# The second layer's feed-forward input as seven block products, and first out chunks split during the last pair

## The diff under test

The second layer's input product now uses the first layer's scheme with 512 tokens, so halves of 256 columns: the functions take the layer `l`. The first chunk stays plain; the other 21 become pairs of seven block products. The modulation groups 24 to 35 are placed in the opening and at every second pair, and the context norm's squares, scaling and low parts are spread over the pairs, with its root kept in `rstd`. Four chunks of hidden values go to memory and back. In both layers, the first two chunks of the out product's source are split into high and low parts around the last pair's last products.

```diff
-SPLIT_STAGES = ("even", "odd", "ffn_in1", "hg", "mla_low", "mla", *OUT)
+SPLIT_STAGES = ("even", "odd", "hg", "mla_low", "mla", *OUT)
...
-STORED = 16
+WIDTH, STORED, FIRST_ROWS, FFN_NORM = (T, LAT), (16, 4), (12, 24), (1, 3)
+FFN_AFTER = ("even_out", "odd_out")
...
-ROWS_AT = {2 * i + 1: 14 + i for i in range(10)}
+ROWS_AT = {2 * i + 1: 2 + i for i in range(10)}
...
-            stream_ffn()
+            stream_pairs(1)
...
+            def weight_low(l, p, j):
+
+                pool.wait_ge(sem("wi_high"), products_read(l, p, j))
                 if p in SUMS:
-                    pool.wait_ge(sem("wi_sum"), 4 * j - 4 + (2, 3, 3, 4)[SUMS.index(p)])
+                    pool.wait_ge(sem("wi_sum"), summed(l, {"P5": "P6", "P6": "P3"}.get(p, p), j))
                 high, low = weight_parts(p, j)
                 nc.gpsimd.tensor_tensor(low, weight_source(p, j), high.bitcast(F32), ALU.subtract).then_inc(sem("wi_low"), 1)
                 if p == "P4":
                     pool.drain()
                     pool.sem_inc(readA, 2)
 
...
+            def wi_products(l):
+
+                pool.wait_ge(readA, readA_after(FFN_AFTER[l], 1, RA - 1))
                 for n, (p, j) in enumerate(PRODUCTS):
-                    weight_low(p, j)
+                    weight_low(l, p, j)
                     if n == 3:
                         for c in range(4):
-                            token_sums(c)
+                            sums_made(l, c)
...
+                    if l and p == "P2" and j in (8, 12):
+                        pe.wait_ge(sem("wi_made"), made(l, "C12", j - 2))
+                        if j == 8:
+                            context_stats()
+                        else:
+                            context_spread()
+                    if l and (p, j) == ("P3", 8):
+                        pe.wait_ge(sem("inv_ready"), 5)
+                    if l and (p, j) == ("P3", 12):
+                        pe.wait_ge(sem("context_kept"), 1)
                     product(p, j).then_inc(sem("wi_read"), 1)
...
-            def ffn_in():
-                name = "ffn_in1"
-
-                def turn(g, opening):
-                    if opening:
-                        ada_rows(g + 24, 1)
-                    for s in range(RA):
-
-                        pe.wait_ge(sem("ffn_up_free" if s % 2 else "ffn_gate_free"), g * 2 + s // 2 + 1)
-                        if s == 0:
-                            continue
-                        if s == 1:
-                            for k in range(DC):
-                                if k == DC - 1 and not opening:
-                                    pe.wait_ge(sem("ffn_up_free"), g * 2 + 2)
-                                    pe.wait_ge(sem("ffn_gate_free"), g * 2 + 2)
-                                    ada_rows(g + 24, 1)
-                                split_product_A(name, g, 0, 0, LAT, 3, [k])
-                                split_product_A(name, g, 1, 2, LAT, 3, [k])
-                            continue
-                        if s == RA - 1:
-                            ada_fold(g + 24, 7, HALF)
-                        split_product_A(name, g, s, 2 * s, LAT, 3)
-
-                for g in range(COUNT[name][0]):
-                    turn(g, g == 0)
-                    if g == 2:
-                        context_stats()
-                    if g == 5:
-                        context_spread()
...
+                    if l and p == "P7":
+                        if j == 9:
+                            norm_root(4)
+                        if j == 12:
+                            act.wait_ge(sem("rstd_spread"), root_done(4))
+                            nc.scalar.activation(rstd[:, LAT:T], ps[:, 3, 0:CTX], ACT.Copy).then_inc(sem("context_kept"), 1)
+                        if 14 <= j < 14 + DC:
+                            shifted(4, j - 14)
                 fifth_copied(PAIRS - 1)
+                gate(PAIRS - 1, left, "C11")
+                name, src = f"ffn_out{l}", hidden_chunk(l)
+                act.wait_ge(sem("wi_made"), made(l, "right", STORED[l] + 1))
+                act.wait_ge(sem("wi_read"), products_read(l, "P3", PAIRS - 1))
+                out_high(name, 0, src)
+                gate(PAIRS - 1, right, "C12")
+                x_back(FFN_NORM[l])
+                out_high(name, 1, src)
...
+            def weight_sum(l, p, j):
 
                 gate, up = ringA[:, 2 * j % RA, :], ringA[:, (2 * j + 1) % RA, :]
                 a11, a12, a21, a22 = gate[:, 0:LAT], gate[:, LAT:D], up[:, 0:LAT], up[:, LAT:D]
                 n = PLACE[p, j]
                 if p == "P5":
-                    for landed, value in pair_landed(j):
+                    for landed, value in pair_landed(l, j):
                         dve.wait_ge(landed, value)
                 if n >= RB:
-                    dve.wait_ge(sem("wi_read"), n - RB + 1)
-                elif n < RA:
-                    dve.wait_ge(readA, readA_after("even_out", 1, n))
+                    dve.wait_ge(sem("wi_read"), slot_read(l, n))
                 in0, in1, op = {"P5": (a21, a22, ALU.add), "P6": (weight_source("P5", j), a11, ALU.subtract),
                                 "P3": (a12, weight_source("P6", j), ALU.subtract), "P7": (a11, a21, ALU.subtract)}[p]
                 if p in ("P6", "P3"):
                     dve.drain()
                 TT(weight_source(p, j), in0, in1, op).then_inc(sem("wi_sum"), 1)
...
+                def context(j):
+
+                    if 2 <= j < 6:
+                        context_squares((2 * j - 4, 2 * j - 3))
+                    if 13 <= j < 13 + DC:
+                        context_scaled(j - 13)
+                    if 14 <= j < 14 + DC:
+                        norm_low(4, j - 14)
...
                 for j in range(1, PAIRS):
                     if j > 1:
                         products(j - 1)
-                    weight_sum("P7", j)
+                    weight_sum(l, "P7", j)
                     corner(j)
                     if j in ROWS_AT:
-                        rows_added(ROWS_AT[j], 4 * (j % 2) + 3)
+                        rows_added(l, ROWS_AT[j], rows_bank(j))
+                    if l and j == 8:
+                        context_inverse()
                     partial(j)
                     upper(j)
                     if j + 1 < PAIRS:
-                        weight_sum("P5", j + 1)
+                        weight_sum(l, "P5", j + 1)
                     lower(j)
                     if j + 1 < PAIRS:
-                        weight_sum("P6", j + 1)
-                        weight_sum("P3", j + 1)
+                        weight_sum(l, "P6", j + 1)
+                        weight_sum(l, "P3", j + 1)
+                    if l:
+                        context(j)
+                name, src = f"ffn_out{l}", hidden_chunk(l)
+                dve.drain()
+                dve.sem_inc(sem("product_free"), 2)
+                out_low(name, 0, src)
                 products(PAIRS - 1)
                 dve.drain()
+                dve.sem_inc(sem("product_free"), 2)
                 dve.sem_inc(sem("source_ready"), 1)
-
-            def ffn_in():
-                name = "ffn_in1"
-                m, b = ada_places(24, 11, 4)
-
-                def turn(g):
-                    for j in range(2):
-                        dve.wait_ge(readA, readA_after(name, g, 2 * j + 1))
-                        dve.wait_ge(sem("ffn_gate_free"), g * 2 + j + 3)
-                        TT(one(hidden_g[:, :, :, 0:LAT], g, j), sg[:, j, 0:LAT], product_ps(4 * j + 2, LAT), ALU.mult)
-                        if j == 1:
-                            dve.wait_ge(sem("ada_sum"), g + 25)
-                            ada_mod(flat(m[:, bass.ds(g, 1), :]), flat(b[:, bass.ds(g, 1), :]), 7, HALF)
-                        dve.drain()
-                        dve.sem_inc(sem("ffn_up_free"), 1)
-
-                context_squares()
-                for g in range(COUNT[name][0]):
-                    turn(g)
-                    if g == 3:
-                        context_inverse()
-                    if g == 6:
-                        context_scaled()
-                    if g == 7:
-                        for c in range(DC):
-                            norm_low(4, c)
-                dve.sem_inc(sem("source_ready"), 1)
+                out_low(name, 1, src)
...
-            norm(3)
-            ffn_in()
-            residual("ffn_out1", MOD["g2", 1], LAT, 4, 5, lambda k: hidden[:, k, 0:LAT])
+            wi_norm(1)
+            wi_products(1)
+            residual("ffn_out1", MOD["g2", 1], LAT, 4, 5, hidden_chunk(1))
```

More of the change, by code:

```diff
@@ L235, in build, with token_sums, tokens_of @@
         rows = arena[:, FREE - 2 * LAT:FREE].rearrange("p (i n) -> p i n", i=2)
-        hidden_g = hidden.rearrange("p (g j) t -> p g j t", j=2)
         assert FREE - ADA >= HC * T + 3 * T + 2 * HALF
[L238 to L243, removed]
+        halves = [[slice(i * w // 2, (i + 1) * w // 2) for i in range(2)] for w in WIDTH]
```

(112 more changed lines are left out.)

352 lines of the change are left out of this document (162 added, 190 removed).

## The program it belongs to

```python
FFN_HIDDEN = ((8 * D_MODEL + 3 * 256 - 1) // (3 * 256)) * 256
...
def modulate(x, g, shift, scale):
    return rmsnorm(x, g) * (1 + scale) + shift
...
def swiglu(h, w_in, w_out):
    g, u = jnp.split(h @ w_in, 2, axis=-1)
    return (jax.nn.silu(g) * u) @ w_out
...
        h = h + g2 * swiglu(modulate(h, norm2_g[l], sh2, sc2), ffn_w_in[l], ffn_w_out[l])
        if need_ctx:
            hc = hc + cg1 * yc
            hc = hc + cg2 * swiglu(modulate(hc, norm2_g[l], csh2, csc2), ffn_w_in[l], ffn_w_out[l])
```

## The kernel as it stood

| what | before |
|---|---|
| median of 3 runs | 3430.53 us (3430.43 to 3435.1) |
| the profiled execution: its time, its span | 3432.8 us, 3431.0 us |
| busy share of the span: PE, PEld, DVE, ACT, POOL | 95%, 83%, 60%, 37%, 33% |
| first layer's seven-product stage (L1098), PE | 469.2 to 809.8 us |
| second layer's plain input product (L809), chunks done (L2900) | 1340.8 to 1588.7 us |
| PE busy, 1345 to 1440 us | 95.00 of 95.00 us |
| POOL busy, 1345 to 1440 us | 64.53 us |
| chain that ended last | PE 68%, DVE 14%, POOL 4%, ACT 3% |

### Profiler output for the unedited kernel

One profiled execution on the slowest core, in us unless ns is written; L12 is line 12 of the kernel. 1 busy time (PEld: TensorE's weight loads), 2 busy tenths in 40 slices (PEclk: granted clock), 3 DMA queues, 4 the chain that ended last, 5 costly groups with the idle time before them and its releaser, 6 DMA issues.

```text
span 3431.0 us, 53879 instructions
## 1 busy us (share of the span) xinstructions
PE 3252.6 (95%) x21096; PEld 2860.8 (83%) x21096; DVE 2044.6 (60%) x3136; ACT 1259.9 (37%) x2098; POOL 1119.4 (33%) x909
## 2 busy tenths in 40 slices
PE   6998989999998988999999999999999998999998
PEld 5776879999986656777799999999999697788876
DVE  4445564445345664024758787887878764566666
ACT  3444253332223451011244434343343233455542
POOL 3331565557544126677800000000000061212225
PEclk8999999999999999999999999999999997999999
DMA  6222244434211024454321111111111321111122
GB/s 264 87 86 111 80 157 158 170 125 178 81 61 38 26 79 166 160 183 165 105 74 49 55 51 46 56 49 44 44 44 32 116 63 62 37 49 37 49 68 80
DMA packets 85482, 307.62 MB, mean 90 GB/s; under 512 B 8480, under 2 KB 10528, under 8 KB 84256
## 3 DMA queue, kind: packets, MB, share of 16 engines
q1 hardware_dynamic: 78544, 286.89, 24.9%
q10 hardware_dynamic: 6736, 17.83, 1.4%
HBM read 281.61 MB, written 23.07 MB: 89 GB/s over the span
## 4 chain that ended last, share of the span: by engine, by line
PE 68%; DVE 14%; issue 5%; DVEq 4%; POOL 4%; ACT 3%; POOLq 2%; DMA 1%; SPq 0%; ACTq 0%
PE ps L809 18%; PE ps L942 13%; PE ps L1098 9%; PE ps L1682 4%; PE ps L1720 2%; DVE arena L3125 2%; POOL ringA_r L665 2%; DVEq L3116 2%; POOLq L663 2%; DVE arena L3115 2%; DVE rstd L3131 2%; PE ps L918 2%; DVE arena L3121 1%; PE ps L1331 1%; DVE arena L3112 1%
## 5 line engine op out<-in xcount | busy, mean ns | idle before, releaser
L662 POOL TENSOR_TENSOR ringB_r<-ringA,consts 128x1024 fp32r<-128x1024 f32 (+1 forms) x226 | 320.5, 1432 | 1547.2 <-DVE arena L3200 1023.5
L809 PE MATMUL ps<-x_r,ringA_r 128*128 128x384 f32 (+1 forms) x1912 | 555.9, 355 | 3.3 <-DVE rstd L3131 2.4
L809 PE MATMUL ps<-x_r,ringB_r 128*128 128x384 f32 (+1 forms) x1912 | 542.4, 348 | 9.7 <-DVE a_r L2577 9.0
L665 POOL TENSOR_TENSOR ringA_r<-ringA,ringB_r 128x1024 fp32r<-128x1024 f32 (+1 forms) x226 | 391.8, 1748 | 21.3 <-issue 0.4
L809 PEld LDWEIGHTS ps<-x_r,ringB_r 128*128 128x128 f32 x1912 | 349.5, 188 | 33.8 <-POOL ringA_r L665 8.7
L809 PE MATMUL ps<-a_r,ringA_r 128*128 128x384 f32 x1472 | 374.2, 335 | 0.0
L809 PEld LDWEIGHTS ps<-x_r,ringA_r 128*128 128x128 f32 x1912 | 338.5, 189 | 30.5 <-DVE rstd L3131 6.0
L942 PE MATMUL ps<-a_r,ringB_r 128*128 128x384 f32 (+1 forms) x1376 | 339.0, 355 | 23.0 <-DVE a_r L2689 13.0
L942 PEld LDWEIGHTS ps<-a_r,ringB_r 128*128 128x128 f32 x1376 | 249.9, 190 | 44.3 <-DVE a_r L2689 21.0
L2689 DVE TENSOR_TENSOR a_r<-arena,a_r 128x768 fp32r<-128x768 f32 (+1 forms) x120 | 180.1, 1539 | 165.3 <-ACT a_r L2123 164.9
L809 PEld LDWEIGHTS ps<-a_r,ringA_r 128*128 128x128 f32 x1472 | 266.0, 188 | 0.0
(11 more groups left out here) (427 smaller groups left out, 6755.5 us busy)
## 6 DMA issues: line engine op xcount, KB each, us to landing
ringA<-streamA SPq DMA_DIRECT2D x232, 512.0 KB, 3.6
arena<-streamC SPq DMA_DIRECT2D x136, 512.0 KB, 6.3
ringB<-streamB SPq DMA_DIRECT2D x100, 512.0 KB, 3.6
x_scratch<-x ACTq DMA_DIRECT2D x8, 1024.0 KB, 6.7
x<-x_in SPq DMA_DIRECT2D x2, 3072.0 KB, 11.8
hid_scratch<-arena SPq DMA_DIRECT2D x16, 384.0 KB, 4.3
arena<-hid_scratch SPq DMA_DIRECT2D x1, 6144.0 KB, 22.3
x<-x_scratch SPq DMA_DIRECT2D x3, 2048.0 KB, 10.0
```

What stands on the lines that cost most here:

```text
L662: nc.gpsimd.tensor_tensor(high_r[:, high_slot, t], ring[:, slot, t], ones[:, 0:1].broadcast_to([P, n]), ALU.mult)
L665: last = nc.gpsimd.tensor_tensor(ring_r[:, slot, t], ring[:, slot, t], high_r[:, high_slot, t].bitcast(F32), ALU.subtract)
L809: mm = nc.tensor.matmul(ps[:, bank + half, 0:tn], wk, src[:, k, t], start=k == 0 and i == 0, stop=k == DC - 1 and i == 2)
```

## Expected

VectorE and GpSimd, excluding one another on SBUF-only operations, were to bound the pairs, with in-order waits and context norm work on top. 3430.5 + 17 (pairs) + 7 (opening) - 8 (ends) = 3446.5; predicted 3446 us, range 3427 to 3466.

## Timing with the edit

The edit cost 0.9% of the run time.

| | before | after |
|---|---|---|
| median | 3430.61 us | 3462.59 us (3462.05 to 3463.28) |
| ratio | | 1.009, 95% interval 1.0073 to 1.0108 |
| the profiled execution: its time, its span | 3432.8 us, 3431.0 us | 3462.18 us, 3460.4 us |
| second layer, first product to first matmul of the out product | 275.2 us (1318.12 to 1593.36) | 301.0 us (1325.47 to 1626.47) |
| the same stage, one chunk or pair | 11.80 us (mean of 21 intervals) | 13.17 us (mean of 20 intervals) |

A forecast was written before the change was run, and what follows sets the result against it.

The forecast's parts named there:

- TensorE's own saving: Second layer's input product: TensorE needs 11.1 us a pair against 11.8 before, 0.7 us less, 15 us in all.
- VectorE and GpSimd exclude one another: Second layer's pairs: SBUF-only operations of both engines cannot overlap, so a pair holds them 11.5 us, over TensorE's 11.1.
- what comes on top: Second layer's pairs: in-order waits and the context norm's vector work raise a pair to 12.6 us, 17 us more in all.
- The opening: Second layer's opening: adds some 7 us, from waits and a low clock like those in the first layer's opening.
- The ends: Out product starts, both layers: splitting first chunks early takes most of a 4.8 us wait away in each, 8 us back.

## Afterwards

### Why the prediction had the direction right and the size half

**The main cause.** The prediction had 16 us more than before, the measured time is 32.0 us more. The change put the context norm's vector operations (the squares of eight chunks with their additions, eight scalings, eight low parts) between the pairs of the second layer's input product. VectorE runs them in order, ahead of the corner sum (the one that the product P6 needs), for which TensorE waits, and each of them may first have to wait until a low part of GpSimd ends. With all of them left out and everything else of the change kept (ScalarE's copies of the context read other values), the kernel took 3431.84 us, 1.0001 of before (0.9992 to 1.0011): they account for 31 of the 32 us. For the squares it is not the arithmetic that does it: cut to 2 of 256 columns, they still took 1.11 us at the median where an undisturbed one takes 0.15, and their pairs still took 14.4 us on average, for 15.8 with all columns. With the same operations moved behind the corner sum the kernel took 3446.87 us, so about half of the loss is their place in the order: the eight pairs with scalings and low parts fell from 13.3 to 11.4 us, the same as without that work, and most of what stayed is in the four with squares, 56 us where they take 47 without the squares. In the kernel before, the same squares ran at the start of the stage, from 1328.0 to 1340.6 us, with VectorE otherwise idle. Three of them or of their additions took 1.96 to 2.46 us beside GpSimd's operations there, and it cost nothing: TensorE was busy for 257.31 of 258.00 us from 1330 to 1588 us.

**TensorE's own saving was right and small.** The prediction had 9.9 us of products (its own factors, 84 x 0.12, give 10.1) and 1.2 us of modulation rows in a pair, 11.1 against 11.8 us before. In the changed kernel one product of 12 matmuls takes 1.38 us (1385.04 to 1386.42), seven 9.7 us, and pairs without rows that nothing disturbs take 10.6 us, with rows 12.3. Without the context operations TensorE was busy for 223.4 of 231.0 us, 11.17 us a pair.

**That VectorE and GpSimd exclude one another was right; that this sets the pair at 11.5 us is not shown.** The prediction summed 7 x 1.29 + 4 x 0.55 + 0.3 = 11.5 us of exclusive time a pair, more than TensorE's 11.1. Without the context operations the mean of 20 intervals is 11.55 us, but the agreement proves little. Seven of these intervals took 10.65 to 10.73 us, under the sum, and those with modulation rows, which are TensorE's work, 12.3. By that trace GpSimd's operations and VectorE's without a PSUM operand together cover 219.9 of the 231.0 us (11.0 a pair), TensorE's 223.4 (11.17 a pair): both are nearly full, and TensorE's own work with 0.38 us of idle time gives the 11.55 as well. That the engines do exclude one another shows barest with the squares cut to 2 columns. The Trainium skill has the same rule in "SBUF — State Buffer", section "SBUF: two separate sides": the shared pair of ports "is an **exclusive lock**, not a bandwidth split", taken by a VectorE operation with two SBUF inputs or a GpSimd one for its whole length; this case's traces agree, with 0.15 us turned into 1.11.

**The step that failed is the size of what comes on top, 12.6 us a pair.** The prediction gave 1.1 us to in-order waits and to the context norm's vector work together and treated the latter as one more item of the sum. Measured, the pairs took 13.17 us. With the seven products and no context operations TensorE was idle for 0.38 us a pair, and the context operations cost 1.6 us a pair, 32.5 us over the 20 (13.17 against 11.55), half of it in the four pairs with squares and half in the last eight. They are four operations in a row in some pairs and none in others, so an average per pair hides that a chain of 0.41 + 1.37 + 1.34 + 0.43 us stands ahead of the very result that TensorE waits for. And the prediction priced no clock in the pairs: behind a wait of 3.5 us the granted clock was at its lower level (0.50 of full speed, 1.2 of 2.4 GHz) and the matmuls were 0.21 instead of 0.12 us apart; the stretch with the squares had a mean clock of 0.89 of full speed. 20 x (13.17 - 12.6) = 11 us of the 16 that were missed come from here.

**The opening was taken twice as dear as it was.** 7 us were predicted, from the waits of 3.2 and 2.9 us in the first layer's opening and the lower clock there (0.66 of full speed from 447 to 452 us in the kernel before, full from 452 us on). TensorE's first product came 3.7 us later relative to the opening's start, with one wait of 3.3 us; the rest of the stage outside the 20 intervals took 1.7 us less than before. Even these 3.7 us are the high end: from the modulation rows to the first product the kernel before took 3.3 us, the changed kernel 7.0, and the four kernels made from it, whose opening is the same, 5.3 to 5.5. In the changed kernel's trace the tile for VectorE's first weight sum landed late, so that the sum met a low part of GpSimd and took 2.49 us; where the tile came in time it took 0.69 us.

**The ends did not give 8 us back.** The prediction took the 4.8 us wait ahead of the first layer's out product as saved. It did go, but SyncE now issues 2 MB of modulation rows between the 6 MB reload of hidden values and the next weight tiles, and one tile came late: TensorE waited 7.1 us for it. Net, the first layer took 3.3 us more. With that load moved behind the weights the kernel took 3456.94 us and the same stretch 2.5 us less than before. So the early split is worth 2.5 us there, with a wait of 1.9 us for the tile still in it. In the second layer the out product's first matmul comes behind a wait of 1.87 us; before, 4.7 us passed from the last gate times up to it, of which 1.9 us were modulation rows and 1.8 us the last wait. That the change also puts the loads of a group of modulation rows behind the reload was not looked at in the prediction (the lines of the diff that do it are not among those printed). That is the second step that failed, with about 7 us: some 4 of the 8 that were hoped for, and 3.3 lost.

**What stays open.** Moved behind the corner sum, the context operations still cost 15 us over leaving them out. By the traces 10.4 us of it are in the 20 intervals (12.07 against 11.55), 8.4 of these in the four with squares, 6.7 us came in stages that the move does not touch, for which no cause is shown, and the rest of the kernel took 1.2 us less. How much of the 8.4 is the waiting for GpSimd and how much the lower clock behind single waits was not separated. No kernel was run that keeps the context norm whole at a place where it costs nothing. That the block products bring nothing even when the context work is gone (1.0001) is a balance. 5 us are won in the pairs, 20 x (11.80 - 11.55), and 1.1 us in the rest of the stage. Against them 3.2 us are lost by the time that the second layer's opening begins (the late tile, a wait of 6.8 us in that run too, is in them), 2.2 us in the opening and 1.1 us in the out product.

### What to carry to other kernels

When a stage is made faster for the engine that sets the pace, look at what the other engines used to do under its cover: work that was free on an idle VectorE became 31 us when the engine got a part in every step. In an in-order queue place side work behind the result that the pace-setting engine needs next (here 15.7 us of the 31), and count operations, not elements, where each may have to wait for another engine's operation of 1.3 us. And where a diff moves a load to another place in a queue, ask which transfer now stands behind it.

### What the runs showed of the hardware that was not expected

- A VectorE operation with both inputs in SBUF that meets a GpSimd operation waits for its end whatever its own size: 2 columns took 147 ns at the least, 1109 ns at the median and 1254 ns at most, 256 columns 414, 1343 and 1529 ns. GpSimd's operations there take 1.29 us. Operations with one input in PSUM were not held up in the same pairs: the corner sum, at 256 and 384 columns over both layers, took 405 to 555 ns, and none of its 42 was longer.
- A wait of 3.49 us of TensorE was followed by matmuls of 256 columns at nearly twice the distance (0.21 us for 0.12), with a granted clock of 0.50; in the run without context operations, where the longest wait for the corner sum was 1.5 us, the granted clock stayed full through all pairs.
- Behind a reload of 6 MB, 2 MB more ahead in the queue moved a weight tile's use by GpSimd from 833.04 to 839.69 us (5.3 us of it counted from the out product's start), while the DMA engines moved 376 GB/s on average from 810 to 845 us; 2 MB at that rate are 5.6 us.
